# A hybrid decoder step on one core: the weight tiles' high and low parts are made on GpSimd instead of VectorE

## The chip, the cores and the metric

One core of one Trainium2 chip runs the whole program. The metric is the device time of one execution in microseconds (us). The core's engines run side by side, each through its own list of instructions in order: TensorE (PE, with its weight loads shown as PEld), VectorE (DVE), ScalarE (ACT), GpSimd (POOL) and SyncE (SP), which here only issues DMAs. Semaphores order them. A difference of about 0.2% is what a measurement of this kernel can tell from none.

## The reference, cut to what matters

Two layers for 1024 prompt tokens and 8 sample tokens that share the weights, all in float32:

```
h = x
layer 0: xn = rmsnorm(h);  h += (gated DeltaNet, 4 heads | retention, 4 heads)(xn @ w_in_a) @ w_out_a
         xn = rmsnorm(h);  h += relu(xn @ w_up)**2 @ w_down          # D_FF = 4096
layer 1: xn = rmsnorm(h);  h += mLSTM(4 heads)(xn @ w_in_c) @ w_out_c
         xn = rmsnorm(h);  h += relu(xn @ w_up)**2 @ w_down
y = rmsnorm(h)             # and the states of the mixers
```

All products with weights are `[1024 x 128]` slices of a weight matrix against 1032 tokens. To come near float32 with the faster fp32r form of matmul, a matrix W is written as hi + lo, with hi = W rounded to fp32r and lo = W - hi (again fp32r), and so is the activation x. The product is then hi*x_hi + hi*x_lo + lo*x_hi.

## The kernel before, in words

The weights lie in HBM as 204 tiles of 128 x (8 x 128) numbers, in the order of use. SP loads tile t into one of two raw buffers (`w_raw`); it may reload a buffer when `w_split` says that its tile is split. A tile is split into `w_hi` and `w_lo`, also two slots each. PE then computes the tile's product in three token thirds of 344 columns, each into its own PSUM bank `proj`: 8 steps of k and 3 matmuls (hi*hi, hi*lo, lo*hi) for each third, so 24 steps and 72 matmuls for a tile (line 336). DVE drains each third (`drain`) and tells PE through `proj_drained`; PE tells DVE through `proj_full`.

Who splits: DVE, in `split` (lines 692 and 694): one copy with rounding, raw to hi, and one subtraction, raw - hi to lo. Both work on 128 x 1024 numbers. It does so in `refill(t)`, right behind its drain of the last third of tile t, for tile t+2, because then the slot is free. DVE's list is in order, so a refill stands between two pieces of the layer's own work.

The mixers are chains that go back and forth between PE, DVE and ACT. PE fills its time in them with steps of the next projections: `weave` runs, at each named place of a mixer, a fixed number of those steps from a table (`DELTA_FILL`, `RETENTION_FILL`, `MLSTM_FILL`). For a DeltaNet head it is 7 steps at "start", 14, 10 and 8 at the three "conv", 4 at each of two "norm", 12 at "operands", and in the scan one at each place. The order on PE is thus set by hand: if DVE is late at such a place, PE stands still. A tile ends with each 24th step, so in a DeltaNet head tiles end inside "conv k", at the start of "operands", in the scan and at the head's end. In the MLP there is no chain: for 8 "up" tiles DVE does four operations on each third (line 1211: times the norm's scale, into `mlp_t`; 1213: squared relu; 1215: hi; 1216: lo), for 8 "down" tiles one (1226: add to h).

GpSimd has one task before: for the first norm it adds the squares of the thirds (`sq_third`, made by ACT) into `ssq` (line 297, 21 additions of 128 x 344). ACT may make a square only when GpSimd has taken the one before it out of the same place in `sq_third`. In that stage ACT makes two thirds of `x_hi` and DVE the other (line 1254) and all of `x_lo` (line 1255), and PE runs the first tile chunk by chunk as they come (line 353).

Names in the rows: `s` are the mixers' work tiles, `bank` the other five PSUM banks, `mix` the mixers' output, `tail_hi`/`tail_lo` an extra weight tile of an output projection.

Of the kernel before, what the change touches and what calls it, by code (L numbers as in the profile page):

```python
# [32 lines left out]
NT = 3  # L33
# [126 lines left out]
def build(nc, io):  # L160
    with ExitStack() as ctx:
# [43 lines left out]
        eps = place("eps", [P, 4])  # L205
        negea = place("neg_exp_a", [P, 1])
        assert cursor[0] <= nc.sbuf_usable_end, (cursor[0], nc.sbuf_usable_end)
        T_third = place("mlp_t", [P, TT], at=extra)
# [23 lines left out]
        w_loaded = [sem("w_loaded0"), sem("w_loaded1")]  # L232
        w_hi_done, w_split = sem("w_hi_done"), sem("w_split")
        proj_full, proj_drained = sem("proj_full"), sem("proj_drained")
# [53 lines left out]
        @block.gpsimd  # L288
        def _(pool):
            for c in range(1, KC):  # L290
                for tt in range(NT):

                    pool.wait_ge(sq_made, 3 * c + tt + 1)
                    if c > 1:

                        pool.wait_ge(ssq_added, 3 * (c - 2) + tt + 1)
                    nc.gpsimd.tensor_tensor(third(SSQ, tt), third(SSQ, tt), third(SQT, tt), ALU.add).then_inc(ssq_added, 1)


# [360 lines left out]
        def _(v):  # L660
# [19 lines left out]

            def drain(t, tt, f, g=0):

                v.wait_ge(proj_full, 48 * g + 3 * t + tt + 1)
                f(PJ[:, tt, 0:TT], tt).then_inc(proj_drained, 1)

            def split(t, g=0, to=None):

                chunks = KC if to is None else to[0].shape[1]
                hi, lo = to or (w_hi[w_slot(t)], w_lo[w_slot(t)])
                src = raw[t % 2][:, 0:chunks, :]  # L690
                v.wait_ge(w_loaded[t % 2], 128 * g + 16 * (t // 2 + 1))
                nc.vector.tensor_copy(hi[:], src).then_inc(w_hi_done, 1)  # L692
                v.wait_ge(w_hi_done, 16 * g + t + 1)
                tt_(lo[:], src, hi[:].bitcast(F32), ALU.subtract).then_inc(w_split, 1)  # L694

            def refill(t, g=0):

                for layer, tail in enumerate(TAILS):
                    if t == tail - 2:
                        split(tail, 0, tail_w[layer])  # L700
                    if tail - 2 <= t < tail:
                        split(t + 3)
                        return
                if t + 2 < TILES:
                    split(t + 2, g)

# [56 lines left out]
            def residual(t, c, at, number, gain, X):  # L763
                for tt in range(NT):
                    hh = H[:, c, tt * TT:(tt + 1) * TT]
                    drain(t, tt, lambda ps, tt: tt_(hh, hh, ps, ALU.add))  # L766
                    v.wait_ge(proj_drained, 3 * t + tt + 1)
                    norm_chunk(c, at, tt, number, gain, X)
                refill(t)

# [9 lines left out]
            def out_partial(s, layer, t0):  # L780
                for j in range(4):
                    dst = s[PARTIAL[layer][j]]
                    for tt in range(NT):
                        drain(t0 + 1 + j, tt, lambda ps, tt: nc.vector.tensor_copy(third(dst, tt), ps))
                        if tt == NT - 1:
                            refill(t0 + 1 + j)
                        yield

            def out_rest(s, layer, t0, number, gain, X, loads):
                t = t0 + 5  # L790
                before = None
                for at, c in enumerate(ORDER[layer]):
                    v.wait_ge(h_in[c], 16 * loads)
                    for tt in range(NT):
                        hh = H[:, c, tt * TT:(tt + 1) * TT]
                        if c not in PARTIAL[layer]:
                            drain(t, tt, lambda ps, tt: tt_(hh, hh, ps, ALU.add))
                            if tt == NT - 1:
                                refill(t)
# [408 lines left out]
            def mlp(t0, X, Y, number, gain, Xn):  # L1208
                def up(t, c, g=0):
                    for tt in range(NT):  # L1210
                        drain(t, tt, lambda ps, tt: tt_(T_third[:], ps, third(rbc, tt), ALU.mult), g)  # L1211
                        v.wait_ge(proj_drained, 48 * g + 3 * t + tt + 1)
# [4 lines left out]
                    refill(t, g)  # L1217

                v.wait_ge(*n.awaited(rbc_ready))
                with n.loop(GROUPS - 1, {dve_step.name: 2 * NT * KC}) as g:  # L1220
                    for c in range(KC):
                        up(t0 + c, c, g)
                    for c in range(KC):
                        for tt in range(NT):
                            hh = H[:, c, tt * TT:(tt + 1) * TT]
                            drain(t0 + 8 + c, tt, lambda ps, tt: tt_(hh, hh, ps, ALU.add), g)  # L1226
                        refill(t0 + 8 + c, g)
                t1 = t0 + 16 * (GROUPS - 1)
# [13 lines left out]
            last.then_inc(setup_done, 1)  # L1242
            split(0)

# [11 lines left out]

            split(1)
            s = slots[0]
# [9 lines left out]
            v.wait_ge(proj_drained, NT)  # L1268
            refill(0)
            first = projections(s, T_AB, 0, 4)  # L1270
# [46 lines left out]
            all_drained(T_GC)  # L1317
            refill(T_GC)
            first = projections(s, T_C, 0, 6)
# [447 lines left out]
```

## Time and profile before

| | |
|---|---|
| time, median of 3 runs | 2963.07 us (2962.67 to 2967.12) |
| the profiled execution | 2962.67 us, of which the span from first to last instruction is 2960.9 us |
| PE busy | 96% of the span |
| DVE busy | 56% |
| ACT busy | 12% |
| POOL busy | 1%, 25 instructions |
| granted TensorE clock, mean | 0.973 of full speed |

Busy shares are averages over stages with different limits: PE may be nearly always busy and still have all its idle time in stages in which another engine is late. Idle time in brackets behind a row of the timeline is that engine's own, with what ended it. "2.3 <- x" names the last thing waited for.

### The profile page before, as it was taken

Reading aid. Unit: us, or ns where it says so; the run is one execution under the profiler, and the core shown is the slowest. Engines: PE = TensorE matmul, PEld = TensorE weight load, DVE = VectorE, ACT = ScalarE, POOL = GpSimd, SP = SyncE. Lnnn points to the kernel's source line nnn. Section 1 sums busy time; section 2 is a strip of 40 time slices with the busy share of each in tenths; the row PEclk is TensorE's granted clock in tenths of the full one; section 3 lists DMA queues with packets and bytes.
Section 4 is the critical chain, followed back from the end, with each engine's and each line's share of the span. In section 5 each row is a group of like instructions: output and inputs, shape, how many; then the busy total and the mean of one; then the engine's idle time right before and its main releaser. Section 6 shows DMA issues by size and latency. Waiting matters only on the chain.

```text
span 2960.9 us, 42692 instructions
## 1 busy us (share of the span) xinstructions
PE 2838.3 (96%) x17818; PEld 2722.2 (92%) x17818; DVE 1649.1 (56%) x3052; ACT 353.9 (12%) x598; POOL 23.2 (1%) x25
## 2 busy tenths in 40 slices
PE   7999999999999999999999999999999999999997
PEld 6878787889899999999999999998889999999997
DVE  6757657565666436254466545456576345363554
ACT  3212203121231000000001111112130000000001
POOL 3000000000000000000000000000000000000000
PEclk8999999999999999999999999999999999999999
DMA  3100101111121111111112112012211111111111
GB/s 116 37 26 19 37 15 37 50 46 51 58 97 43 45 49 43 50 44 50 43 50 94 51 50 59 29 59 66 81 51 43 51 44 50 44 48 46 50 43 72
DMA packets 42693, 151.12 MB, mean 51 GB/s; under 512 B 5768, under 2 KB 7688, under 8 KB 41488
## 3 DMA queue, kind: packets, MB, share of 16 engines
q1 hardware_dynamic: 30528, 111.20, 11.5%
q10 hardware_dynamic: 11984, 37.22, 3.4%
q8 instruction: 149, 2.44, 0.3%
q14 instruction: 32, 0.26, 0.0%
HBM read 130.32 MB, written 18.08 MB: 50 GB/s over the span
## 4 chain that ended last, share of the span: by engine, by line
PE 76%; DVE 5%; issue 1%; DMA 0%; ACT 0%; DVEq 0%; ACTq 0%; SPq 0%
PE proj L336 67%; PE bank L382 7%; PE bank L369 1%; PE bank L379 1%; DVE x_lo L778 0%; PE bank L588 0%; DVE w_lo L694 0%; PE bank L363 0%; DVE w_hi L692 0%; DVE s L733 0%; DVE h L1368 0%; DVE s L894 0%; DVE s L893 0%; DVE s L892 0%; DMA w_raw<-w_all 0%
## 5 line engine op out<-in xcount | busy, mean ns | idle before, releaser
L336 PE MATMUL proj<-x_hi,w_hi 128*128 128x344 f32 x4788 | 1577.5, 329 | 29.4 <-DVE x_lo L778 7.9
L336 PE MATMUL proj<-x_lo,w_hi 128*128 128x344 f32 x4788 | 1542.7, 322 | 0.0
L336 PE MATMUL proj<-x_hi,w_lo 128*128 128x344 f32 x4788 | 1542.7, 322 | 0.0
L336 PEld LDWEIGHTS proj<-x_hi,w_hi 128*128 128x128 f32 x4788 | 912.8, 191 | 58.9 <-issue 41.8
L336 PEld LDWEIGHTS proj<-x_lo,w_hi 128*128 128x128 f32 x4788 | 913.4, 191 | 2.7 <-issue 1.0
L336 PEld LDWEIGHTS proj<-x_hi,w_lo 128*128 128x128 f32 x4788 | 912.3, 191 | 0.0
L1226 DVE TENSOR_TENSOR h<-h,proj 128x344 f32<-128x344 f32 x144 | 73.9, 513 | 372.2 <-PE proj L336 372.2
L694 DVE TENSOR_TENSOR w_lo<-w_raw,w_hi 128x1024 fp32r<-128x1024 f32 x202 | 247.6, 1226 | 7.0
L1211 DVE TENSOR_TENSOR mlp_t<-proj,rbc 128x344 f32<-128x344 f32 x192 | 99.1, 516 | 257.2 <-PE proj L336 257.2
L382 PE MATMUL bank<-s,s 128*128 128x128 f32 x1408 | 195.3, 284 | 9.1 <-DVE s L953 8.4
L382 PEld LDWEIGHTS bank<-s,s 128*128 128x128 f32 x1408 | 175.3, 196 | 14.8 <-DVE s L953 9.5
L1407 ACT ACTIVATE ssq<-h 128x344 f32<-128x344 f32 x15 | 7.1, 482 | 1293.1 <-DVE h L766 1293.1
L692 DVE CAST w_hi<-w_raw 128x1024 fp32r<-128x1024 f32 x202 | 138.6, 686 | 1.2 <-ACT ssq L1407 0.6
L733 DVE TENSOR_TENSOR s<-proj,rbc 128x344 f32<-128x344 f32 x156 | 78.6, 513 | 100.1 <-PE proj L336 96.9
L1216 DVE TENSOR_TENSOR x_lo<-mlp_u,x_hi 128x344 fp32r<-128x344 f32 x192 | 99.4, 518 | 6.5
L1213 DVE SCALAR_TENSOR_TENSOR mlp_u<-mlp_t 128x344 f32<-128x344 f32 x192 | 99.4, 518 | 6.6
L1215 DVE CAST x_hi<-mlp_u 128x344 fp32r<-128x344 f32 x192 | 65.3, 340 | 6.5
L1407 ACT ACTIVATE sq_third<-h 128x344 f32<-128x344 f32 x105 | 50.8, 484 | 142.8 <-DVE h L766 138.0
L1496 ACT ACTIVATE s<-bank 128x128 f32<-128x128 f32 x64 | 17.8, 277 | 414.2 <-PE bank L382 414.2
L379 PE MATMUL bank<-consts,s 128*128 128x128 f32 x416 | 56.8, 276 | 9.8 <-DVEq L679 4.4
L766 DVE TENSOR_TENSOR h<-h,proj 128x344 f32<-128x344 f32 x48 | 24.6, 512 | 68.9 <-PE proj L336 68.6
L379 PEld LDWEIGHTS bank<-consts,s 128*128 128x128 f32 x416 | 46.3, 141 | 17.0 <-DVEq L679 10.1
(266 smaller groups left out, 1746.2 us busy)
## 6 DMA issues: line engine op xcount, KB each, us to landing
w_raw<-w_all SPq DMA_DIRECT2D x204, 512.0 KB, 3.4
h<-x SPq DMA_DIRECT2D x8, 516.0 KB, 9.6
h<-x ACTq DMA_DIRECT2D x8, 516.0 KB, 5.9
h_spill<-h ACTq DMA_DIRECT2D x8, 516.0 KB, 2.7
h<-h_spill ACTq DMA_DIRECT2D x8, 516.0 KB, 6.3
y<-h ACTq DMA_DIRECT2D x8, 516.0 KB
sample_C<-state_c ACTq DMA_DIRECT2D x4, 1024.0 KB, 4.9
s_state_c<-sample_C ACTq DMA_DIRECT2D x4, 1024.0 KB
```

The lines of the kernel that those rows point to most:

```text
L336: last = nc.tensor.matmul(PJ[:, tt, 0:TT], w[slot][:, k, :], x[:, k, tt * TT:(tt + 1) * TT], start=(at == 0 and j == 0), stop=(at == len(o ...
L379: per_chunk(b, reader, half, lambda o, c: nc.tensor.transpose(o, chunk(src, c), ident))
L382: return nc.tensor.matmul(o, l, r, start=start, stop=stop)
L692: nc.vector.tensor_copy(hi[:], src).then_inc(w_hi_done, 1)
L694: tt_(lo[:], src, hi[:].bitcast(F32), ALU.subtract).then_inc(w_split, 1)
L733: return tt_(third(dst, tt), ps, third(rbc, tt), ALU.mult)
L1211: drain(t, tt, lambda ps, tt: tt_(T_third[:], ps, third(rbc, tt), ALU.mult), g)
L1213: step(stt(U_third[:], T_third[:], 0.0, T_third[:], ALU.max, ALU.mult))
L1215: step(nc.vector.tensor_copy(hi, U_third[:]))
L1216: tt_(lo, U_third[:], hi.bitcast(F32), ALU.subtract).then_inc(x_ready, 1)
L1226: drain(t0 + 8 + c, tt, lambda ps, tt: tt_(hh, hh, ps, ALU.add), g)
L1407: act(third(SQT if at else SSQ, tt), hh, ACT.Square).then_inc(sq_made, 1)
```

## The change

DVE's `split` and `refill` go, with all their calls. GpSimd gets a `split` with the same waits, and a list of its own: tiles 0 and 1 first, then the 21 additions of the first norm, and then all other tiles in order. For tile t it waits until the raw tile has landed and until PE has finished all three thirds of tile t-2 (`proj_full`), which is what made the slot free; it no longer waits for DVE's drain. The rounding to hi is written as a multiplication of raw with a tile of ones (`one`, 128 x 8, repeated over 128 columns), since GpSimd is given a `tensor_tensor` for it; the subtraction stays as it was. Both go through one line each (300 and 303 of the changed kernel). The loops of the MLP on DVE keep their order; only the arithmetic of their semaphore values is written differently. Between the tails the calls stand in two-tile loops (`run`).

```
@@ gpsimd
+            def split(t, i, free, to=None):
+                chunks = KC if to is None else to[0].shape[1]
+                hi, lo = to or (w_hi[w_slot(t)], w_lo[w_slot(t)])
+                src = raw[t % 2][:, 0:chunks, :]
+                pool.wait_ge(w_loaded[t % 2], 16 * i + 16 * (t // 2 + 1))
+                if free is not None:
+                    pool.wait_ge(proj_full, free)
+                nc.gpsimd.tensor_tensor(hi[:], src, one[:, 0:chunks].unsqueeze(2).broadcast_to([P, chunks, P]),
+                                        ALU.mult).then_inc(w_hi_done, 1)
+                pool.wait_ge(w_hi_done, 2 * i + t + 1)
+                nc.gpsimd.tensor_tensor(lo[:], src, hi[:].bitcast(F32), ALU.subtract).then_inc(w_split, 1)
+            def run(t0, t1):
+                with pool.Fori(0, (t1 - t0) // 2) as i:
+                    for t in (t0, t0 + 1):
+                        split(t, i, 6 * i + 3 * t - 3)
+                if (t1 - t0) % 2:
+                    split(t1 - 1, 0, 3 * t1 - 6)
+            nc.gpsimd.memset(one[:], 1.0).then_inc(w_one, 1)
+            pool.wait_ge(w_one, 1)
+            for t in range(2):
+                split(t, 0, None)
             for c in range(1, KC):
                 for tt in range(NT):
...
+            t = 2
+            for layer, tail in enumerate(TAILS):
+                run(t, tail)
+                split(tail, 0, 3 * tail - 3, tail_w[layer])
+                for t in (tail + 1, tail + 2):
+                    split(t, 0, 3 * t - 6)
+                t = tail + 3
+            run(t, TILES)
@@ vector
-            def split(t, g=0, to=None):
...
-                v.wait_ge(w_loaded[t % 2], 128 * g + 16 * (t // 2 + 1))
-                nc.vector.tensor_copy(hi[:], src).then_inc(w_hi_done, 1)
-                v.wait_ge(w_hi_done, 16 * g + t + 1)
-                tt_(lo[:], src, hi[:].bitcast(F32), ALU.subtract).then_inc(w_split, 1)
-            def refill(t, g=0):
...
                 for tt in range(NT):
                     drain(t, tt, f)
-                    if tt == NT - 1:
-                        refill(t)
                     yield
```

GpSimd's list at the start of the program, before; the buffers of `w_raw`, `w_hi` and `w_lo` carry numbers here:

```order
L1747 ISA
L1747 MEMSET const-float32-0.0 128x1
L1747 MEMSET const-float32-1.0 128x1
L1747 MEMSET const-bfloat16-1.0 128x1
L1747 MEMSET const-uint8-127 128x1
L288 UNCONDITIONAL_BRANCH
L297 ISA
L297 TENSOR_TENSOR ssq<-ssq,sq_third 128x344 x21
```

And the same place of the changed kernel:

```order
L289 UNCONDITIONAL_BRANCH
L313 MEMSET one 128x8
L300 ISA
L300 TENSOR_TENSOR w_hi_51<-w_raw_49,one 128x1024
L303 TENSOR_TENSOR w_lo_53<-w_raw_49,w_hi_51 128x1024
L300 TENSOR_TENSOR w_hi_52<-w_raw_50,one 128x1024
L303 TENSOR_TENSOR w_lo_54<-w_raw_50,w_hi_52 128x1024
L325 TENSOR_TENSOR ssq<-ssq,sq_third 128x344 x21
```

Four operations of 128 x 1024 now stand ahead of the first addition.

DVE's list in a DeltaNet head, from the norm of q and k to the first operands, before (`s_4` and `s_5` are q and k, `s_10` and `s_12` their norms' scales):

```order
L876 SCALAR_TENSOR_TENSOR s_4_85<-s_4_85,s_10_91 128x1032
L877 TENSOR_TENSOR s_10_91<-s_4_85,s_7_88 128x1032
L879 TENSOR_TENSOR s_5_86<-s_5_86,s_12_93 128x1032
L880 TENSOR_TENSOR s_14_95<-s_5_86,s_8_89 128x1032
L733 TENSOR_TENSOR s_0_81<-proj,rbc 128x344
L692 CAST w_hi_51<-w_raw_49 128x1024
L694 TENSOR_TENSOR w_lo_53<-w_raw_49,w_hi_51 128x1024
L733 TENSOR_TENSOR s_1_82<-proj,rbc 128x344
L906 TENSOR_TENSOR s_16_97<-bank,s_11_92 128x512 x2
```

And of the changed kernel, where the same lines have numbers that are 10 to 17 higher:

```order
L886 SCALAR_TENSOR_TENSOR s_4_86<-s_4_86,s_10_92 128x1032
L887 TENSOR_TENSOR s_10_92<-s_4_86,s_7_89 128x1032
L889 TENSOR_TENSOR s_5_87<-s_5_87,s_12_94 128x1032
L890 TENSOR_TENSOR s_14_96<-s_5_87,s_8_90 128x1032
L750 TENSOR_TENSOR s_0_82<-proj,rbc 128x344
L750 TENSOR_TENSOR s_1_83<-proj,rbc 128x344
L916 TENSOR_TENSOR s_16_98<-bank,s_11_93 128x512 x2
```

The pair of the refill is gone from DVE's list; GpSimd has it, and starts it when PE ends a tile, which in this stretch is while DVE is at the norm's four operations.

## Rows read from the trace of the kernel before

**Rows 1.** the page: busy time, chain by engine, the two split lines

```profile
PE 2838.3 (96%) x17818; PEld 2722.2 (92%) x17818; DVE 1649.1 (56%) x3052; ACT 353.9 (12%) x598; POOL 23.2 (1%) x25
PE 76%; DVE 5%; issue 1%; DMA 0%; ACT 0%; DVEq 0%; ACTq 0%; SPq 0%
L694 DVE TENSOR_TENSOR w_lo<-w_raw,w_hi 128x1024 fp32r<-128x1024 f32 x202 | 247.6, 1226 | 7.0
L692 DVE CAST w_hi<-w_raw 128x1024 fp32r<-128x1024 f32 x202 | 138.6, 686 | 1.2 <-ACT ssq L1407 0.6
```

**Rows 2.** waits of PE: us in total, times, longest

```profile
PE bank L363 <- DVE ssq L723: 10.8, 3, 4.5
PE bank L369 <- DVE gate_cols L1349: 1.9, 1, 1.9
```

**Rows 3.** timeline of DVE, first stage: start us, duration us, operation

```profile
28.93 3.41 DVE L1255 SCALAR_TENSOR_TENSOR x_lo<-h,vec,x_hi 128x344 fp32r<-128x344 f32 x3
32.27 1.05 DVE L1254 TENSOR_SCALAR x_hi<-h,vec 128x344 fp32r<-128x344 f32 x1
...
35.36 0.38 DVE L1254 TENSOR_SCALAR x_hi<-h,vec 128x344 fp32r<-128x344 f32 x1
35.78 1.55 DVE L1255 SCALAR_TENSOR_TENSOR x_lo<-h,vec,x_hi 128x344 fp32r<-128x344 f32 x3
```

**Rows 4.** GpSimd's additions, by line: ns min/median/max, first and last start

```profile
L297 POOL TENSOR_TENSOR ssq<-ssq,sq_third x21: 923/1187/1200, 11.1 to 33.1; 128x344 f32<-128x344 f32 x21
```

**Rows 5.** the first two loads of w_raw, by tile, 0 to 8.5 us

```profile
L280 SPq DMA_DIRECT2D w_raw<-w_all x1: 442/442/442, 2.9 to 2.9; - x1
...
DMA to landing us min/median/max: 4.2/6.3/8.4
```

**Rows 6.** the MLP: 32 tiles in the chain, two DVE lines

```profile
1272.53 362.69 PE proj L336 x2304
...
L1211 DVE TENSOR_TENSOR mlp_t<-proj,rbc 128x344 f32<-128x344 f32 x192 | 99.1, 516 | 257.2 <-PE proj L336 257.2
L1215 DVE CAST x_hi<-mlp_u 128x344 fp32r<-128x344 f32 x192 | 65.3, 340 | 6.5
```

**Rows 7.** timeline of DVE at a DeltaNet head's end

```profile
336.86 1.23 DVE L1067 TENSOR_TENSOR s<-s,s 128x1032 f32<-128x1032 f32 x1
...
340.61 1.22 DVE L694 TENSOR_TENSOR w_lo<-w_raw,w_hi 128x1024 fp32r<-128x1024 f32 x1
341.75 0.75 DVE L835 TENSOR_SCALAR s<-s,vec 128x1032 f32<-128x1032 f32 x1
```

**Rows 8.** timeline of DVE in the head's norm, and PE behind it

```profile
249.64 1.24 DVE L876 SCALAR_TENSOR_TENSOR s<-s,s 128x1032 f32<-128x1032 f32 x1 [1.62 <-ACT s L1400]
253.45 1.23 DVE L880 TENSOR_TENSOR s<-s,s 128x1032 f32<-128x1032 f32 x1
...
255.27 1.91 PE L379 MATMUL bank<-consts,s 128*128 128x128 f32 x16
```

**Rows 9.** timeline of PE in the head's scan, behind a refill

```profile
308.93 0.49 PE L382 MATMUL bank<-state,s 128*128 128x128 f32 x2 [1.66 <-DVEq L679]
```

**Rows 10.** timeline of PE behind two heads' conv, stage sums behind the second

```profile
370.48 0.53 PE L369 MATMUL bank<-s,consts 128*128 128x344 f32 x1 [2.40 <-ACT s L1397]
...
493.02 0.91 PE L369 MATMUL bank<-s,consts 128*128 128x344 f32 x1 [3.94 <-ACT s L1397]
...
493.00:497.00 4.00, 3.98 (x8) 2.56 (x9) 2.34 (x3) 2.96 (x6) 0.00 (x0) 0.50 0.02 4
```

**Rows 11.** timeline of a retention head: DVE's rope, PE behind it

```profile
662.25 1.23 DVE L894 TENSOR_TENSOR s<-s,s 128x1032 f32<-128x1032 f32 x1
...
667.58 1.97 PE L379 MATMUL bank<-consts,s 128*128 128x128 f32 x16 [1.80 <-DVE s L898]
```

**Rows 12.** timeline of DVE at the end of output projection 0

```profile
900.90 0.57 DVE L719 SCALAR_TENSOR_TENSOR x_lo<-h,vec,x_hi 128x344 fp32r<-128x344 f32 x1
901.39 0.51 DVE L723 TENSOR_TENSOR ssq<-ssq,sq_third 128x344 f32<-128x344 f32 x1
```

More of the change, by code:

```diff
@@ L206, in build @@
         negea = place("neg_exp_a", [P, 1])
+        one = place("one", [P, KC])
         assert cursor[0] <= nc.sbuf_usable_end, (cursor[0], nc.sbuf_usable_end)
@@ L232, in build @@
         w_loaded = [sem("w_loaded0"), sem("w_loaded1")]
-        w_hi_done, w_split = sem("w_hi_done"), sem("w_split")
+        w_one, w_hi_done, w_split = sem("w_one"), sem("w_hi_done"), sem("w_split")
         proj_full, proj_drained = sem("proj_full"), sem("proj_drained")
@@ L679, in tell, with drain @@
                 v.sem_inc(*n.made(sem))
-            def drain(t, tt, f, g=0):
-                v.wait_ge(proj_full, 48 * g + 3 * t + tt + 1)
+            def drain(t, tt, f):
+                v.wait_ge(proj_full, 3 * t + tt + 1)
                 f(PJ[:, tt, 0:TT], tt).then_inc(proj_drained, 1)
-            def split(t, g=0, to=None):
-                chunks = KC if to is None else to[0].shape[1]
-                hi, lo = to or (w_hi[w_slot(t)], w_lo[w_slot(t)])
-                src = raw[t % 2][:, 0:chunks, :]
-                v.wait_ge(w_loaded[t % 2], 128 * g + 16 * (t // 2 + 1))
-                nc.vector.tensor_copy(hi[:], src).then_inc(w_hi_done, 1)
-                v.wait_ge(w_hi_done, 16 * g + t + 1)
-                tt_(lo[:], src, hi[:].bitcast(F32), ALU.subtract).then_inc(w_split, 1)
-            def refill(t, g=0):
[L698 to L705, printed above, removed]
             def vcol(k):
@@ L768, in residual @@
                     norm_chunk(c, at, tt, number, gain, X)
-                refill(t)
             def out_start(layer, X):
@@ L784, in out_partial @@
                         drain(t0 + 1 + j, tt, lambda ps, tt: nc.vector.tensor_copy(third(dst, tt), ps))
-                        if tt == NT - 1:
-                            refill(t0 + 1 + j)
                         yield
@@ L797, in out_rest @@
                             drain(t, tt, lambda ps, tt: tt_(hh, hh, ps, ALU.add))
-                            if tt == NT - 1:
-                                refill(t)
                         else:
@@ L1208, in mlp, with up @@
             def mlp(t0, X, Y, number, gain, Xn):
-                def up(t, c, g=0):
+                def up(t, c):
                     for tt in range(NT):
-                        drain(t, tt, lambda ps, tt: tt_(T_third[:], ps, third(rbc, tt), ALU.mult), g)
-                        v.wait_ge(proj_drained, 48 * g + 3 * t + tt + 1)
+                        drain(t, tt, lambda ps, tt: tt_(T_third[:], ps, third(rbc, tt), ALU.mult))
+                        v.wait_ge(proj_drained, 3 * t + tt + 1)
                         step(stt(U_third[:], T_third[:], 0.0, T_third[:], ALU.max, ALU.mult))
@@ L1216, in up @@
                         tt_(lo, U_third[:], hi.bitcast(F32), ALU.subtract).then_inc(x_ready, 1)
-                    refill(t, g)
                 v.wait_ge(*n.awaited(rbc_ready))
@@ L1221, in mlp @@
                     for c in range(KC):
-                        up(t0 + c, c, g)
+                        up(t0 + 16 * g + c, c)
                     for c in range(KC):
@@ L1225, in mlp @@
                             hh = H[:, c, tt * TT:(tt + 1) * TT]
-                            drain(t0 + 8 + c, tt, lambda ps, tt: tt_(hh, hh, ps, ALU.add), g)
-                        refill(t0 + 8 + c, g)
+                            drain(t0 + 16 * g + 8 + c, tt, lambda ps, tt: tt_(hh, hh, ps, ALU.add))
                 t1 = t0 + 16 * (GROUPS - 1)
@@ L1242, in _ @@
             last.then_inc(setup_done, 1)
-            split(0)
             for c in range(KC):
@@ L1255, in _ @@
                     stt(lo, hh, gain, hi.bitcast(F32), ALU.mult, ALU.subtract).then_inc(x_ready, 1)
-            split(1)
             s = slots[0]
@@ L1268, in _ @@
             v.wait_ge(proj_drained, NT)
-            refill(0)
             first = projections(s, T_AB, 0, 4)
@@ L1317, in _ @@
             all_drained(T_GC)
-            refill(T_GC)
             first = projections(s, T_C, 0, 6)
```

## The prediction, written before the changed kernel ran

> **What bounds the kernel now.** I read the page first: PE is busy for 2838 of 2961 us and makes up 76% of the chain that ended last, DVE 5%; the split costs DVE 247.6 + 138.6 = 386 us in 202 pairs of 1226 + 686 ns [rows 1]. So DVE's busy time is not what ends the program, and taking 386 us off it buys nothing by itself; what counts is the few places at which PE stands still for DVE. The waits of PE name them: norms (`ssq`, 10.8 us in 3 waits), the first weighted gate of layer 1 and others like them [rows 2], the end of the conv stretch of each DeltaNet head [rows 10], its scan [rows 9], and the operands of a retention head [rows 11]. Then I read the timeline around each of these, and last the one stage in which GpSimd works already [rows 3, 4].
>
> That stage holds the price of the change. While GpSimd adds, three of DVE's `x_lo` take 3.41 us; with GpSimd done, three take 1.55, so 0.62 more each. The `x_hi` goes from 0.38 to 1.05, 0.67 more [rows 3]. GpSimd's own addition takes 0.92 at the least, when nobody was ahead of it, and 1.19 in the middle [rows 4]. One operation of each, in turn: they do not run side by side but shut each other out, for about 0.65 us for each GpSimd operation of 344 columns. The two kinds of DVE operation that show it are one with two tensors in SBUF and one with one tensor in SBUF on both sides.
>
> **Step 1: GpSimd's speed.** A split operation has 1024 columns in place of 344. By columns, the time in which it shuts DVE out is 0.65 x 1024/344 = 1.9 us. From below: 0.65, if none of it grew with the columns. From above: the whole of the shortest addition, 0.92 x 1024/344 = 2.75. I take 1.9, since it is the measured quantity scaled by the work. A split then costs a DVE that has such operations queued 3.8 us, against 1.9 (0.69 + 1.23) when it did the refill itself: 1.9 to 2.0 us worse at each place where DVE is the late one. It breaks even at 0.96 us for each operation.
>
> **Step 2: the MLP, nothing.** 32 tiles take 362.69 us, 11.33 each [rows 6]. GpSimd needs two operations of at most 2.75 us and may wait for two of DVE's, so it is done within 8 us; `w_split` comes in time. DVE's work on an up tile is 3 x (0.52 + 0.52 + 0.34 + 0.52) = 5.7 us (two of the four by their rows, the others are of the first one's length) [rows 6], with both blocks 9.5 of 11.33. What hides the block is PE's own tile; that cover is gone at a block of (11.33 - 5.7)/2 = 2.8 us, just above my upper bound. The reloads of `w_raw` go out when GpSimd's split ends, a few us later than now, with more than a tile's time in hand. DVE's drains take one tensor from PSUM, and I count them as free of the block.
>
> **Step 3: the start, +5 us.** GpSimd does the second tile's split ahead of the first addition. Its raw tile is issued at 2.9 and lands 8.4 later, at 11.3 [rows 5]; two operations of 1.9 + 0.3 and one of DVE between them end at 16.2, while the first addition starts at 11.1 now [rows 4]. ACT can run only one chunk of squares ahead of the additions, `x_hi` behind them in its list stops too, and DVE and PE with it. From there the lockstep of 21 additions goes on as before, 5 us later, and PE's second tile waits for the norm that follows. From below 0 (if DVE, which has fewer operations left by then, made it good), from above 2.75 in place of 1.9 twice: +7.
>
> **Step 4: the DeltaNet heads, +19.6 us.** PE ends a tile at four points of a head, and from there GpSimd shuts DVE out twice. Inside conv DVE works without a gap on 1.2 us operations with two tensors in SBUF, and PE stands at its end for 2.40 us already [rows 10]: 4 heads x 2.0 = 8.0. At the head's end the same, DVE runs through 1067, 1068 and the refill straight into the next head's first conv operation [rows 7]: 3 x 2.0 = 6.0 (the fourth is covered by the load of the retention table). In the norm the tile ends just when the four operations 876 to 880 start, at 249.6; they end at 254.7, PE needs them at 255.27 and has not waited [rows 8]. The refill stood behind them, not in front. So 3.8 us of block against 0.6 of slack puts PE's next operation 3.2 later, of which the refill that is gone gives back about 1: 4 x 2.3 = 9.2. In the scan the refill is on the path, PE waits 1.66 for it [rows 9], and DVE's operations there read one tensor from PSUM: 4 x -1.66 = -6.6. Last, PE's clock: behind a wait of 3.94 us the first matmul took 0.91 us and the granted clock of the next 4 us was 0.50 (1.2 of 2.4 GHz), behind one of 2.40 us it took 0.53 [rows 10]; three heads go from about 2.4 to over 4 us of wait. I put 1 us for each, +3.0, since most of the slower fill lies beside DVE's late norm. Together 8.0 + 6.0 + 9.2 - 6.6 + 3.0 = 19.6.
>
> The step rests on which of DVE's operations are shut out. In the trace only operations with SBUF on both sides were beside GpSimd [rows 3]; none with a tensor from PSUM was. The Trainium skill, page "SBUF — State Buffer", section "Who interferes with whom", says that the pair of ports that the two engines share is an exclusive lock, and that a DVE instruction with at most one SBUF input outside the 2-port modes does not contend. Without that rule the four scans would cost 3.8 - 1.66 in place of giving 1.66, and the sum would be 15 us higher.
>
> **Step 5: the other places.** Retention heads: the tile ends inside the rope, where DVE runs until PE, which stands 1.80 us [rows 11]; 3.8 of block, 1.9 of refill gone, about 1 beside drains: +1 for each of the last three, and +2 for the last one's `x_lo` of the mixer, +5. Output projections: twice in each PE waits on a chain of `x_lo` and `ssq` that starts with a refill [rows 12]; the block by hi takes the refill's place, the one by lo (1.9) comes on top: 4 x 1.9 = +7.6. Layer 1's gates: the refill goes, and a copy from PSUM follows: -1.9 [rows 2]. mLSTM heads: tiles end where DVE reads PSUM or has slack: 0.
>
> **Sum.** 5 + 19.6 + 5 + 7.6 - 1.9 = 35.3 us over the profiled execution's 2962.67, which is 0.4 under the median: 2998.
>
> **Rivals.** A: the block is longer than its columns say, the whole operation of 2.75 us. For it: the hand-over has a price that I only infer, and the multiplication by a repeated column is not in the trace. Against: 1.9 explains the rows. It would add 1.7 at each of 17 places, +29: about 3027, and the MLP would be at its edge. B: DVE's slack takes up most: the tiles end at other points than the fill table says, or the gaps move so that one delay hides another. Then the five scans and gates give back what the rest costs: about 2963. Against: conv and norm have no gap. C, the other side: the block hardly grows with the columns. Below 0.96 us an operation it is cheaper than the refill was, and at 0.65 the 11 places in the heads give back 0.6 each, the scans 6.6, the gates 1.9, the output projections about 3; with +1 at the start that is -17: 2946. Against: an operation whose length did not grow with its columns would be unlike every DVE row.
>
> **Chances.** Forecast 0.62, A 0.17, B 0.09, C 0.12. Forecast and A are slower by over 0.2% (5.9 us, what a measurement here tells from none): 0.79. B is within it: 0.09. C faster: 0.12. The range takes in A up to 3030 and cuts off most of C: 2964 to 3030; the forecast's own is 2978 to 3018.
>
> **What would show it.** In the changed profile: operations of GpSimd of 2.2 us alone and near 3 beside DVE; DVE's 1.23 us operations of conv and norm at 3.1 when they meet one, and its PSUM operations unchanged; PE's wait ahead of line 379 of the norm new at about 3 us, in conv 2 more than now; the scan's 1.66 gone; MLP stretches of 362.7 us as before; the first addition at 16. It would be wrong if DVE's operations kept their length beside GpSimd's, or if the MLP's stretches grew.

## The result, and the profile of the changed kernel

The changed kernel takes 3010.97 us (median of 4 runs, 3005.99 to 3012.96) against 2963.16 before (4 runs, 2962.67 to 2967.12): 1.0152 times the time before, 95% interval 1.0140 to 1.0164. It is slower by 48 us. The profiled execution has a span of 3009.5 us; before it was 2960.9, so the two traces differ by 48.6.

The page, with the lines that answer to [rows 1] (busy time and count of each engine, the chain by engine, then line, operation, count | busy us, mean ns):

```profile
PE 2855.5 (95%) x17818; PEld 2734.7 (91%) x17818; DVE 1648.8 (55%) x2644; ACT 353.6 (12%) x598; POOL 943.8 (31%) x434
PE 72%; DVE 5%; issue 3%; POOL 1%; ACT 1%; DMA 0%; DVEq 0%; ACTq 0%; POOLq 0%; SPq 0%
L303 POOL TENSOR_TENSOR w_lo<-w_raw,w_hi 128x1024 fp32r<-128x1024 f32 x202 | 518.3, 2566 | 15.9
L300 POOL TENSOR_TENSOR w_hi<-w_raw,one 128x1024 fp32r<-128x1024 f32 x202 | 393.7, 1949 | 1987.2 <-PE proj L374 1974.3 <-DMA w_raw<-w_all 7.3 <-PE proj L391 5.6
```

DVE has 408 instructions fewer, 386 us of work that is gone, and is still busy for 1648.8 us. What was taken off came back as time in which its other operations were held off, and the profile counts that as busy. Which ones, the view by line shows (ns min/median/max):

```profile
L300 POOL TENSOR_TENSOR w_hi<-w_raw,one x202: 1894/1898/2965, 5.0 to 2967.8; 128x1024 fp32r<-128x1024 f32 x101
L303 POOL TENSOR_TENSOR w_lo<-w_raw,w_hi x202: 2339/2498/4292, 6.9 to 2969.7; 128x1024 fp32r<-128x1024 f32 x101
L1223 DVE SCALAR_TENSOR_TENSOR mlp_u<-mlp_t x192: 516/518/1768, 951.2 to 2900.3; 128x344 f32<-128x344 f32 x192
L1225 DVE CAST x_hi<-mlp_u x192: 339/341/2420, 951.8 to 2902.1; 128x344 fp32r<-128x344 f32 x192
L1221 DVE TENSOR_TENSOR mlp_t<-proj,rbc x192: 506/516/519, 950.6 to 2899.7; 128x344 f32<-128x344 f32 x192
L750 DVE TENSOR_TENSOR s<-proj,rbc x156: 452/516/519, 54.5 to 2085.8; 128x344 f32<-128x344 f32 x156
```

`x_hi` of the MLP (SBUF on both sides) goes from 0.34 to 2.42 us when it meets a `w_lo`; the two lines that read a projection from PSUM never pass 0.52, though 66 of the 192 and 51 of the 156 run beside a GpSimd split, as that starts at the very moment at which they are due. The norm of the first DeltaNet head, where the prediction saw four DVE operations in a row [rows 8] (start us, duration us; in brackets the idle time ahead and what ended it):

```profile
133.10 2.32 POOL L300 TENSOR_TENSOR w_hi<-w_raw,one 128x1024 fp32r<-128x1024 f32 x1 [14.67 <-PE proj L374]
133.70 2.81 DVE L887 TENSOR_TENSOR s<-s,s 128x1032 f32<-128x1032 f32 x1
135.50 3.24 POOL L303 TENSOR_TENSOR w_lo<-w_raw,w_hi 128x1024 fp32r<-128x1024 f32 x1
136.54 3.29 DVE L889 TENSOR_TENSOR s<-s,s 128x1032 f32<-128x1032 f32 x1
139.86 1.23 DVE L890 TENSOR_TENSOR s<-s,s 128x1032 f32<-128x1032 f32 x1
141.15 1.19 PE L417 MATMUL bank<-consts,s 128*128 128x128 f32 x5 [2.94 <-DVE s L890]
```

L887 and L889 are 1.23 us operations: one is held for 1.58, the other for 2.06. GpSimd in turn waits for the DVE operation that runs when it comes (2.32 in place of 1.90). PE, which had waited here neither in the head of [rows 8] nor in this one, stands for 2.94; a wait of 0.34 seven microseconds later, which was for the refill, is gone.

Where the 48.6 us arise, by the start of the same matmul in both traces:

| matmul at (before, us) | place reached | later by (us) | in this stretch |
|---|---|---|---|
| 44.20 | first regular tile | 4.63 | +4.63 |
| 100.06 | behind the gates of layer 0 | 1.25 | -3.38 |
| 124.96 | conv of head 0 | 5.61 | +4.36 |
| 143.60 | behind the norm of head 0 | 9.74 | +4.13 |
| 247.78, 266.42 | conv and norm of head 1 | 12.71, 16.81 | +2.98, +4.09 |
| 370.48, 389.12 | conv and norm of head 2 | 19.51, 23.64 | +2.71, +4.12 |
| 493.02, 513.57 | conv and norm of head 3 | 26.37, 26.94 | +2.73, +0.57 |
| 597.04 | first retention head | 31.03 | +4.09 |
| 855.20 | output projection 0 | 33.54 | +2.51 |
| 902.99 | norm behind it | 39.88 | +6.34 |
| 1652.38 | end of MLP 0 | 38.79 | -1.09 |
| 1724.69 | gates of layer 1 | 36.94 | -1.85 |
| 1803.83 | first mLSTM head | 38.92 | +1.99 |
| 2136.92 | output projection 1 | 40.29 | +1.37 |
| 2240.01 | behind it | 48.44 | +8.15 |
| 2943.57 | MLP 1 | 48.59 | +0.15 |

The second row is a gain. At the gates of layer 0 PE stood behind a refill, first before and then in the changed kernel:

```profile
93.98 2.16 PE L369 MATMUL bank<-gate_rows_a,consts 36*128 36x344 f32 x6 [2.07 <-DVE gate_cols L1287]
```

```profile
96.76 2.00 PE L407 MATMUL bank<-gate_rows_a,consts 36*128 36x344 f32 x6 [0.21 <-DVE gate_cols L1292]
```

The wait is 1.86 shorter, and the granted clock from 96 to 100 us, which was 0.61 before, is 1.00. So most of the 4.63 us of the start are back before the first conv, which then costs 4.4.

At a conv the new wait is not where the old one was. In head 1 of the changed kernel:

```profile
252.85 0.42 PE L374 MATMUL proj<-x_hi,w_hi 128*128 128x344 f32 x1 [3.64 <-DVE s L750]
...
260.50 1.97 PE L407 MATMUL bank<-s,consts 128*128 128x344 f32 x6 [0.69 <-ACT s L1401]
```

and before:

```profile
247.78 1.97 PE L369 MATMUL bank<-s,consts 128*128 128x344 f32 x6 [2.35 <-ACT s L1397]
```

PE waits for a drain of a projection (`L750`). The drain itself is not held off, but it stands in DVE's list behind operations that were. The old wait behind it shrinks from 2.35 to 0.69, so that PE waits 2.0 us more in all.

### The profile page after: what moved, and what is told of

Read it like the earlier page. It is cut to its first block, busy times and chain, and to the rows that moved or that the text cites. A ratio compares the mean times of both kernels' runs of the same rounds, so it can differ in the third digit from the quotient of the medians.

```text
span 3009.5 us, 43237 instructions
## 1 busy us (share of the span) xinstructions
PE 2855.5 (95%) x17818; PEld 2734.7 (91%) x17818; DVE 1648.8 (55%) x2644; ACT 353.6 (12%) x598; POOL 943.8 (31%) x434
## 4 chain that ended last, share of the span: by engine, by line
PE 72%; DVE 5%; issue 3%; POOL 1%; ACT 1%; DMA 0%; DVEq 0%; ACTq 0%; POOLq 0%; SPq 0%
PE proj L374 64%; PE bank L420 6%; PE bank L407 1%; DVE ssq L740 1%; DVE x_lo L736 1%; PE bank L417 0%; DVE s L904 0%; POOL w_lo L303 0%; DVE x_lo L792 0%; POOL w_hi L300 0%; PE bank L401 0%; DVE s L903 0%; PE bank L626 0%; DVE h L1372 0%; DVE s L902 0%
## 5 line engine op out<-in xcount | busy, mean ns | idle before, releaser
L300 POOL TENSOR_TENSOR w_hi<-w_raw,one 128x1024 fp32r<-128x1024 f32 x202 | 393.7, 1949 | 1987.2 <-PE proj L374 1974.3
L303 POOL TENSOR_TENSOR w_lo<-w_raw,w_hi 128x1024 fp32r<-128x1024 f32 x202 | 518.3, 2566 | 15.9
L1235 DVE TENSOR_TENSOR h<-h,proj 128x344 f32<-128x344 f32 x144 | 73.8, 512 | 441.9 <-PE proj L374 441.9
L1225 DVE CAST x_hi<-mlp_u 128x344 fp32r<-128x344 f32 x192 | 198.1, 1032 | 6.6
L1223 DVE SCALAR_TENSOR_TENSOR mlp_u<-mlp_t 128x344 f32<-128x344 f32 x192 | 179.1, 933 | 6.6
L750 DVE TENSOR_TENSOR s<-proj,rbc 128x344 f32<-128x344 f32 x156 | 77.8, 512 | 122.8 <-PE proj L374 120.1
L736 DVE SCALAR_TENSOR_TENSOR x_lo<-h,vec,x_hi 128x344 fp32r<-128x344 f32 x72 | 68.4, 949 | 1.1 <-ACT sq_third L1411 0.2
```

The costliest lines, as they stand in the source:

```text
L300: nc.gpsimd.tensor_tensor(hi[:], src, one[:, 0:chunks].unsqueeze(2).broadcast_to([P, chunks, P]), ALU.mult).then_inc(w_hi_done, 1)
L303: nc.gpsimd.tensor_tensor(lo[:], src, hi[:].bitcast(F32), ALU.subtract).then_inc(w_split, 1)
L736: stt(lo, hh, vcol(gain + c), hi.bitcast(F32), ALU.mult, ALU.subtract).then_inc(x_ready, 1)
L1235: drain(t0 + 16 * g + 8 + c, tt, lambda ps, tt: tt_(hh, hh, ps, ALU.add))
```

## Experiments

Each kernel differs from the changed one only as its diff shows. `BY_DVE` is the set of tiles that DVE splits, with the instructions and at the places of the kernel before; GpSimd splits the others.

```
+ BY_DVE = ...
  # gpsimd
- for t in (t0, t0 + 1): split(t, ...)
+ for t in (t0, t0 + 1) if t not in BY_DVE: split(t, ...)
  # vector: split(t) and refill(t) of the kernel before, at their places
+ if t not in BY_DVE: return
```

This is shortened: where the other engine splits the tile before, each also waits for that split (`w_split`) ahead of its `w_lo`.

### Is the cost local? GpSimd in the MLPs alone

```
+ BY_DVE = set(range(T_MLP0 + 2)) | set(range(T_GC, T_MLP1 + 2))
```

> GpSimd splits only the tiles of the two MLPs (124 of the 202 full tiles: from the third of each MLP to its last); the start, the heads, the gates and both output projections are split by DVE as in the kernel before. Theory (the cost lies only where DVE is the late engine, and the MLPs hide GpSimd's block): the whole difference of 48 us goes, 2963 +- 3 us, and PE's time from the first to the last MLP tile stays at 362.7 us for 32 tiles. Rival (part of the cost is spread over all tiles, by slower operations or by the clock, also in the MLPs): 124/202 of the difference stays, about 2992.

2965.65 us (10 runs), 1.0002 of the time before (0.9992 to 1.0011): nothing is left of the difference, though 124 tiles are still split by GpSimd. 32 tiles of MLP 0 in its chain, start and length:

```profile
1271.72 362.69 PE proj L398 x2304
```

That is the 362.69 of [rows 6]. The hold is there (an `x_hi` of the MLPs still takes up to 2.42 us) and costs nothing, because PE's own tile hides it. In this profile PE is level with before up to the gates of layer 1 (-0.73 us at 1724) and 4 us late behind them with the same instructions and waits; from 1724 on its granted clock is 0.50, 1.2 of 2.4 GHz, for 8 us. By this much one execution can differ from another by the clock alone.

### The start

```
+ BY_DVE = {0, 1}
```

> Only the first two tiles are split by DVE again, where the kernel before splits them; the other tiles by GpSimd. Theory (the second tile's split stands ahead of GpSimd's first addition and moves all that follows): PE's first regular tile comes 4.6 us earlier and stays so, 3011 - 4.6 = 3006.4. Rival (the delay is absorbed, since the first head waits for other things): 3011, no change.

3002.8 us: 8.2 less than the changed kernel, where 4.6 was expected. By position the first regular tile comes 5.0 earlier (-0.39 against before). The other 3 arise later: behind the norms of heads 0 and 1 the delay grows by 2.49 in place of 4.13 and 4.09, as PE's wait in the first is 1.37 in place of 2.94 and its clock stays at 1.00 behind it. Why GpSimd's hold falls better there when all starts 5 us earlier was not tested.

### One place of a DeltaNet head at a time

```
+ BY_DVE = {T_AB + 6, T_AB + 11, T_AB + 17, T_AB + 20}  # conv of head 0, norm of 1, end of 2, scan of 3
```

> All by GpSimd but four tiles, which DVE splits as before: in DeltaNet head 0 the one at the conv boundary, in head 1 the one in the norm, in head 2 the one at the head's end, in head 3 the one in the scan. Theory (each place has its own price, by the prediction's terms and the shifts seen): head 0 about -2.0, head 1 -2.3 (the shift seen there is 4.1, so up to -4), head 2 -2.0, head 3 +1.7 with the wait of 1.66 back in the scan: together -4.6 to -6.5 us, about 3005. Rival (the places share one cost, that a tile's split is late or the clock falls anyway, so one place alone gives nothing): 3011 +- 1.

2998.88 us: -12.1, where -4.6 to -6.5 was expected. By position, against the changed kernel: conv of head 0 -1.7; norm of head 1 -3.2, and -1.6 right behind it; end of head 2, up to the conv of head 3, -2.9. In the scan of head 3 the wait of 1.66 us is back; with the stretch behind it that is +0.7. Together that is -8.7. So the rival (one shared cost) is out, as it expected no change. But the places that were not touched gain too: the norm of head 0 adds 2.48 in place of 4.13, and from there to the conv of head 1 the delay changes by -0.09 in place of +2.98. The prices are thus not independent, and the run does not separate them cleanly. Part of what goes with a delay is a step of about 1.5 us of the clock.

### The output projections

```
+ BY_DVE = set(range(T_OUTA, T_MLP0 + 2)) | set(range(T_OUTC, T_MLP1 + 2))
```

> Whole operations; all by GpSimd but the tiles that are split during the two output projections (11 in each layer), which DVE splits as in the kernel before. Theory (the output projections cost what the shifts show, 6.3 in the first and 7.6 in the second, and not the 3.8 each of the prediction; 5.4 of the second by a tile whose split comes late): -14 us, 2997, and the wait of 5.40 for w_lo gone. By the prediction's own term: -7.6, 3003. Rival (the delay there is one that comes from the heads and shows up here): no change, 3011.

2992.73 us: -18.2 by the medians, -16.4 between the two traces. The norm's wait is what it was, 4.49, in both layers; in layer 1:

```profile
2242.92 1.52 PE L425 MATMUL bank<-ssq,consts 128*128 128x344 f32 x2 [4.49 <-DVE ssq L792]
```

The delay does not grow any more in either (31.66 to 31.80 from 855 to 903, 32.33 to 32.32 from 2137 to 2211, by the positions before), in place of 6.3 and 7.6; that is 13.8. Another 1.8 goes in the last retention heads and 0.8 in the mLSTM heads, where part of these tiles is split. The -7.6 of the prediction is too small by half. What the changed kernel shows there (DVE at two tiles' ends in projection 0, PE behind them; then DVE, GpSimd and PE ahead of projection 1):

```profile
921.23 2.16 DVE L736 SCALAR_TENSOR_TENSOR x_lo<-h,vec,x_hi 128x344 fp32r<-128x344 f32 x1
923.31 2.71 DVE L740 TENSOR_TENSOR ssq<-ssq,sq_third 128x344 f32<-128x344 f32 x1
...
933.98 2.16 DVE L736 SCALAR_TENSOR_TENSOR x_lo<-h,vec,x_hi 128x344 fp32r<-128x344 f32 x1
936.06 2.65 DVE L740 TENSOR_TENSOR ssq<-ssq,sq_third 128x344 f32<-128x344 f32 x1
...
942.87 1.51 PE L401 MATMUL bank<-ssq,consts 128*128 128x344 f32 x2 [9.09 <-DVE ssq L740]
...
2184.27 4.78 DVE L828 TENSOR_TENSOR x_lo<-mix,x_hi 128x344 fp32r<-128x344 f32 x2
2186.18 2.49 POOL L303 TENSOR_TENSOR w_lo<-w_raw,w_hi 128x1024 fp32r<-128x1024 f32 x1
2189.15 0.63 PE L374 MATMUL proj<-x_hi,w_hi 128*128 128x344 f32 x1 [5.40 <-POOL w_lo L303]
```

and the same two places before:

```profile
898.61 0.51 DVE L797 TENSOR_TENSOR h<-h,proj 128x344 f32<-128x344 f32 x1 [0.50 <-PE proj L336]
...
2145.77 0.94 DVE L818 TENSOR_TENSOR x_lo<-mix,x_hi 128x344 fp32r<-128x344 f32 x2
2146.81 0.39 PE L336 MATMUL proj<-x_hi,w_hi 128*128 128x344 f32 x1 [1.73 <-issue]
```

A split holds DVE for 1.6 + 2.1 = 3.7 where the refill took 1.95, and DVE had half a microsecond to spare per tile. So the excess is not paid once at the end: it is carried from tile to tile, and from 918.8 to 941.6 DVE has no gap. The delay grows by 1.75 at the projection's start and by 4.6 at the norm's wait. Ahead of projection 1 PE waits 5.40 where it waited 1.73. The row names GpSimd's `w_lo`, and my expectation took it at its word, a split that is late. The times say otherwise: `w_lo` ends at 2188.67, the second of two `x_lo` at 2189.05, and PE starts 0.10 behind that, as it did before (2146.71 and 2146.81). The two `x_lo` took 0.94 and now 4.78, held by both halves of a split: 3.84 of hold, 3.67 of added wait. It is the same mechanism as elsewhere.

### The same work in more instructions

```
- nc.gpsimd.tensor_tensor(hi[:], src, one...)
+ for k in range(n): nc.gpsimd.tensor_tensor(hi[:, q*k:q*(k+1), :], src[:, q*k:q*(k+1), :], one...)
  # and lo in the same way; q = chunks // n; n = 2, 4 or 8: 512, 256 or 128 columns
```

This is shortened too. With 256 columns each of the four `w_hi` pieces signals that it is done; in all other versions in pieces only the last one does.

> Each split operation of GpSimd is cut into 4 of 256 columns, the same work in 8 instructions. Theory (GpSimd shuts DVE out for the length of one instruction, in proportion to its columns): a 1.23 us operation of DVE beside it grows by about 0.5 us each instead of 1.85 once; over a whole split the sum is no smaller, so the time stays at 3011 or rises by up to 10 us for the added starts of instructions. Rival (a whole instruction's hold does not grow with its columns, about 1.9 each): every place pays four times as much, over 3060. Rival (short holds fit into DVE's gaps): well under 3011.

2963.43 us, 0.9995 of before (0.9985 to 1.0006). The whole loss is gone with the same arithmetic on GpSimd, so my theory (the sum is no smaller) falls, and the rival that short holds fit in is what happened. Gone means balanced: by position this version is still 4.4 us late at the first regular tile, and it makes that good where a refill is gone from PE's path. The norm of head 0 again:

```profile
131.53 4.75 POOL L306 TENSOR_TENSOR w_hi<-w_raw,one 128x256 fp32r<-128x256 f32 x4 [11.36 <-PE proj L403]
132.38 1.30 DVE L953 TENSOR_TENSOR s<-s,s 128x1032 f32<-128x1032 f32 x1 [0.26 <-ACT s L1473]
133.71 1.53 DVE L954 TENSOR_TENSOR s<-s,s 128x1032 f32<-128x1032 f32 x1
```

In these rows the two engines alternate by instruction. Behind each of its 1.23 us operations DVE now lets one short piece through, not a whole operation; it loses 0.07 and 0.30 in place of 1.58 and 2.06, and it is GpSimd that waits (4 pieces in 4.75 us; alone 4 x 0.61).

> Each split operation of GpSimd in 2 pieces of 512 columns. The law read so far: a GpSimd operation holds DVE off for its own length less 0.33 us (1.57 of 1.90, 2.05 of 2.38, 0.28 of 0.61, 0.41 of 0.74), once for each DVE operation that waits, and then lets one DVE operation through. By it a 512 piece takes 1.12 (hi) or 1.36 us (lo) alone and holds 0.79 or 1.03: an x_hi of the MLP that meets it goes from 0.34 to 1.1 or 1.4. In the norm four DVE operations meet four pieces, 3.6 us as with whole operations, in conv fewer meet one; so the time stands between the quarters (2963) and the whole (3011), nearer to the whole: 2985 to 3005. Rival (any cut gives the whole gain back, since it is the queueing of whole operations that costs): 2963 +- 4.

> Each split operation of GpSimd in 8 pieces of 128 columns. By the law (own length less 0.33): a piece takes 0.53 (hi) or 0.59 us (lo) alone and holds 0.20 or 0.26, so DVE loses still less at each operation; but a split takes 16 x 0.56 = 8.9 us alone, and up to 4.1 more where pieces wait for DVE's nine operations of an up tile, 13 against PE's 11.33 for a tile. Theory: in the heads no worse than the quarters (within 3 us), but on the up tiles the split comes late, PE shows waits on w_lo there, and the MLP grows by up to 1.7 us for each of 64 tiles: 2963 to 3070, with the MLP's 362.7 us exceeded. Rival (DVE's operations and the pieces overlap well enough): MLP unchanged, 2960 +- 4.

| columns | GpSimd alone, hi / lo (us) | `x_hi` or `x_lo` held for, hi / lo | own length - hold | time (us) | ratio to before |
|---|---|---|---|---|---|
| 1024 | 1.90 / 2.40 | 1.58 / 2.06 | 0.32 / 0.34 | 3010.97 | 1.0152 (1.0140 to 1.0164) |
| 512 | 1.04 / 1.29 | 0.72 / 1.00 | 0.32 / 0.29 | 2978.22 | 1.0046 (1.0031 to 1.0061) |
| 256 | 0.61 / 0.74 | 0.29 / 0.42 | 0.32 / 0.32 | 2963.43 | 0.9995 (0.9985 to 1.0006) |
| 128 | 0.40 / 0.46 | 0.08 / 0.15 | 0.32 / 0.31 | 2957.07 | 0.9975 (0.9965 to 0.9986) |

The lengths alone are medians; for the `w_lo` of 1024 columns, which often meets DVE, the commonest (2.40 in 54 of 202). The holds of 1024 columns are those of the norm above. The others come from the MLP's `x_hi` (0.34 us alone) and `x_lo` (0.52 alone): with 512 columns the longest `x_hi` met a `w_hi` piece and the longest `x_lo` a `w_lo` piece; with 256 and 128 the `x_hi` fall into three groups of about a third each, free, behind a `w_hi` piece (the median) and behind a `w_lo` piece (the maximum). With 512, 256 and 128 columns (ns min/median/max):

```profile
L1291 DVE CAST x_hi<-mlp_u x192: 339/340/1062, 914.6 to 2865.5; 128x344 fp32r<-128x344 f32 x192
L1292 DVE TENSOR_TENSOR x_lo<-mlp_u,x_hi x192: 516/518/1518, 915.0 to 2866.6; 128x344 fp32r<-128x344 f32 x192
L314 POOL TENSOR_TENSOR w_lo<-w_raw,w_hi x404: 1259/1293/3202, 7.2 to 2935.6; 128x512 fp32r<-128x512 f32 x135
```

```profile
L1289 DVE CAST x_hi<-mlp_u x192: 339/632/761, 908.9 to 2851.5; 128x344 fp32r<-128x344 f32 x192
L306 POOL TENSOR_TENSOR w_hi<-w_raw,one x808: 606/614/2657, 4.9 to 2920.1; 128x256 fp32r<-128x256 f32 x162
```

```profile
L1291 DVE CAST x_hi<-mlp_u x192: 339/420/486, 899.4 to 2840.8; 128x344 fp32r<-128x344 f32 x192
L306 POOL TENSOR_TENSOR w_hi<-w_raw,one x1616: 388/400/2446, 5.0 to 2910.4; 128x128 fp32r<-128x128 f32 x180
```

The law stands over a factor of eight in size: a GpSimd operation holds DVE off for its own length less 0.32 us (0.29 to 0.34). The length is the one that the profile lists; pieces of 128 columns that follow each other start every 0.36 and 0.42 us, 0.04 less than their lengths. So cutting helps twice. Less is held in all (per split 3.6 us with 1024 columns, 1.8 with 128), and, the larger part, a chain of DVE operations meets only as many pieces as it has operations. The halves suggest that the second part is the larger: 512 columns still hold 2 x (0.72 + 1.00) = 3.4 us per split, and yet 33 of the 48 us are gone. I had expected 2985 to 3005 there, since I let all four pieces meet the chain of the norm; three did (0.72, 0.73 and 0.96), the wait was 1.70, and no clock step followed it. With 128 columns the MLP did not grow either (32 tiles in 362.66 us), so my fear for it was wrong.

### Both together, and too far

> Pieces of 256 columns, and the first two tiles split by DVE as before. Theory: the start's 2.8 us that the quarters still lose come back, and the scans' and retention heads' gains stay: 2963.4 - 2.8 to -4.4 = 2960 +- 2, faster than the kernel before by 0.1%. Rival (the gain is taken up by the next wait or by the clock): 2963.4.

2958.04 us, 0.9975 (0.9963 to 0.9986): -5.4 by the medians. By position 4.2 are gained at the first regular tile, but most of it is lost again on the way: the two profiled executions end only 1.2 us apart. That this step alone pays is thus less sure than the medians say.

> Pieces of 128 columns, and the first two tiles split by DVE as in the kernel before. In the quarters the same edit gave 5.4 us (2963.4 to 2958.0). Theory (GpSimd's 16 pieces for each of the first two tiles are what the start loses, 6.6 us at PE's first regular tile; a 128 piece holds DVE off for 0.07 or 0.13 us, so nothing else changes): 2957.1 - 5 to -6.6 = 2951 +- 2, faster than the kernel before by 0.4%. Rival (the first head takes up part of it, as PE waits there for other things): 2955.

2945.86 us (5 runs), 0.9940 of before (0.9927 to 0.9953). This version beats both kernels, by 18 us and by 65. Against `pieces_of_128` it is -11.2, twice what was expected; but the runs of that one spread over 10 us (2951.17 to 2961.05), and from its profiled execution to this one's it is -6.1. Its busy times:

```profile
PE 2831.6 (96%) x17818; PEld 2718.3 (92%) x17818; DVE 1382.3 (47%) x2648; ACT 353.7 (12%) x598; POOL 1518.5 (52%) x3250
```

DVE's busy time has fallen by 267 us now, and what the change was for shows: PE no longer waits in the scan (1.66, [rows 9]) or in the rope (1.80, [rows 11]), and its idle time in gaps of over 0.3 us is 78.9 us for 89.4.

```
+ for c, e in halves: nc.gpsimd.tensor_tensor(hi[:, c, e:e+64], src[:, c, e:e+64], one...)  # 16 + 16 pieces
```

> Pieces of 64 columns, 16 for w_hi and 16 for w_lo, and the first two tiles split by DVE. By the lengths of 1024, 512, 256 and 128 columns (1.90, 1.04, 0.61, 0.40 for w_hi; 2.38, 1.27, 0.74, 0.46 for w_lo) such a piece takes 0.29 or 0.32 us alone; less 0.33 there is no hold left. Theory (hold = own length - 0.33, nothing below that): DVE's operations keep their length (0.34 and 0.52 in the MLP), DVE's busy time falls by some 45 us more, to 1330, and the time is 2949 +- 3, a little under that with 128 columns. Rival (each piece still costs DVE a hand-over of some 0.1 us, and there are twice as many): DVE's operations at 0.1 over their length more often, 2953 to 2960. If GpSimd's 32 pieces took over 11.33 us beside DVE, the MLP would grow.

2959.55 us (12 runs), 0.9982 (0.9973 to 0.9991): 14 us worse than 128 columns by the medians, 9.6 between the two traces. The time lies in the rival's range (2953 to 2960), but its reason is at most a small part. DVE's operations are free, but for `mlp_u`, the first behind a PSUM operation, which still loses 0.1, and the MLP hides that (32 tiles in 362.65 us). The split itself now comes too late. Waits of PE (us in all, times, longest):

```profile
PE proj L404 <- POOL w_lo L313: 31.0, 8, 9.5
```

DVE by line, and the timeline ahead of the longest of these waits:

```profile
L1288 DVE SCALAR_TENSOR_TENSOR mlp_u<-mlp_t x192: 516/610/668, 903.6 to 2843.6; 128x344 f32<-128x344 f32 x192
L1290 DVE CAST x_hi<-mlp_u x192: 339/341/346, 904.3 to 2844.3; 128x344 fp32r<-128x344 f32 x192
```

```profile
2042.26 4.53 POOL L313 TENSOR_TENSOR tail_lo<-w_raw,tail_hi 128x64 fp32r<-128x64 f32 x16
...
2050.95 7.90 POOL L313 TENSOR_TENSOR w_lo<-w_raw,w_hi 128x64 fp32r<-128x64 f32 x16
2058.90 0.66 PE L404 MATMUL proj<-x_hi,w_hi 128*128 128x344 f32 x1 [9.54 <-POOL w_lo L313]
```

Here the releaser is the one named: the last piece ends at 2058.85, 0.05 ahead of PE. Beside a busy DVE 16 pieces take 7.9 us where they take 4.5 alone, presumably since each may have to wait for one of DVE's operations.

## Why the prediction came out as it did, step by step

The forecast was slower, 2998 us in a range of 2964 to 3030; it is slower, at 3011. The hold, the MLP and the gates of layer 1 came out near their size, the output projections cost twice their term, and the DeltaNet stretch came near its term partly by luck.

**Step 1, the hold: right.** Taken at 1.9 for each operation; measured 1.58 and 2.06, 1.82 on average, and not the 2.75 of rival A nor the 0.65 of rival C. B (slack takes up most) is out by the time. That it scales with the columns was an approximation that happened to fit: the hold is the length less 0.32, and the two kinds of operation differ. The rule that the forecast leaned on, "SBUF — State Buffer", section "Who interferes with whom" of the Trainium skill, held: the PSUM lines above stay at 0.52 us. Without it the sum would have been 15 us higher.

**Step 2, the MLP: right.** 32 tiles in the changed kernel's MLP 1, start and length:

```profile
2627.69 362.66 PE proj L374 x2304
```

**Step 3, the start: right where it was priced** (+4.63 for +5; the first addition starts at 15.6 for 16), short in what follows: taken back, it gives 8.2, of which 3 lie in the first two heads.

**Step 4, the DeltaNet heads: mechanism right, 24.0 for 19.6, and a gain left out.** The delay grows by 22.3 from the first tile to the norm of head 3, and the scan behind that takes 1.66 off: 20.7. That this is so near 19.6 is luck. The stretch holds the gates of layer 0, which give 3.4 back and for which the prediction has no term, though it has one for those of layer 1. Without them the heads cost 24.0. The scans' waits of 1.66 are gone. Conv with the head's end, less the scan, is +2.7 to +3.0 a head, by my terms 2.3; the conv of head 0 is +4.4 for 2.0. In head 1 DVE is 8.5 us late at the head's last two operations and 12.7 late behind conv, 4.2 more for the 4.0 of two holds. PE's waits grow by only 2.2 there, since its own matmuls also take longer, and at the matmul of [rows 10], where I had over 4 us of wait, it waits less than before. The norm is the term that was mis-sized: +4.1 in three heads for 2.3. Of that 2.6 are the waits (2.94 for 0.34): the refill that is gone gives back 0.34 and not 1. The rest is the clock, which I had put at 1 us for a whole head. The four microseconds from 142, right behind the wait, and the same stretch before (columns: PE, PEld, DVE, ACT and POOL busy with counts, then granted clock, DMA share, GB/s):

```profile
142.00:146.00 4.00, 4.00 (x26) 4.00 (x25) 3.05 (x5) 0.00 (x0) 0.00 (x0) 0.65 0.02 4
```

```profile
133.00:137.00 4.00, 4.00 (x37) 3.84 (x36) 4.00 (x7) 0.00 (x0) 0.00 (x0) 1.00 0.38 130
```

A clock of 0.65 in place of 1.00 for 4 us is 1.4 us of matmul work. In head 3 the norm costs 0.57 and not 4.1; there the clock was at 0.50 before as well [rows 10].

**Step 5, retention heads: the sum about right, the places not.** +5 predicted, +8.3 measured (4.09 + 2.51 in the table, and the 1.66 of head 3's scan, which lies in that stretch). I had counted the first of them as covered by the load of the retention table. PE's wait there went from 3.32 to 8.32. The split at head 3's end makes the first rope operation 1.9 us later in spite of the load, and the next tile is split inside the rope, where its halves hold two operations for 1.10 and 2.02. The other three cost less than I thought.

**Step 5, output projections: the step that failed.** +7.6 predicted; the changed kernel shows 6.3 and 8.2, and giving these tiles back to DVE took 13.8 off inside the projections. The step priced each split alone, 1.9 at two places in each projection. Three of the four came near that (1.75 at the start of projection 0, 1.65 and 1.5 in projection 1). What the runs showed in place of the rest is a hold carried from tile to tile by a DVE with 0.5 us to spare (the norm's wait 9.09 for 4.49), and one place ahead of projection 1, two `x_lo` that both meet a half of a split, at the full 3.8 with no refill to give back.

**Step 5, gates: right, and given back.** The wait of 1.94 is gone (-1.85 at 1724), but some 70 us on the clock falls further than it did (PE's part of the stage sums: us, busy, granted clock; the changed kernel, then the one before):

```profile
1831.00:1835.00 4.00, 4.00 (x17) 0.50 0.01 4
1835.00:1839.00 4.00, 4.00 (x19) 0.65 0.00 0
```

```profile
1792.00:1796.00 4.00, 4.00 (x32) 0.94 0.02 4
1796.00:1800.00 4.00, 4.00 (x19) 0.63 0.00 0
```

The two traces differ by 48.6 and the sum was 35.3. Of the 13.3 between them 6.9 are the output projections, 3.3 the retention heads, 1.1 the DeltaNet stretch (4.4 in the heads less 3.4 at the gates of layer 0), 2.0 the gates' gain that did not stay, 1.4 the mLSTM heads (put at 0), less 0.4 at the start and 1.1 in MLP 0. What decides when PE's clock falls these runs do not settle; `pool_in_mlp_only` shows only that the same instructions can meet a lower clock in another execution.

## What to carry to other kernels

When two engines shut each other out of SBUF, the price is not the sum of what is moved but, at each place where the second engine is late, one hold for each of its waiting operations; so ask how many such operations stand in a row ahead of the engine that sets the end. Moving elementwise work to GpSimd paid here in short instructions (128 columns, 0.4 us, hold 0.1), and it lost again once the cut made the moved work itself late (64 columns). A sum that comes out near should still be read place by place: here a gain of 3.4 us without a term hid that the heads cost 4.4 more than theirs. Busy time does not show the loss: DVE was rid of 386 us of work and its busy time stayed.

## What the runs showed of the hardware

- The hold is the GpSimd operation's own length less 0.32 us, for 128 to 1024 columns, whether it reads one full tensor or two. What part of an instruction those 0.32 us are, no run tells.
- The two engines take turns by instruction wherever the rows above show both with work: DVE waits for the operation that runs, GpSimd for the DVE operation that runs (4 pieces in 4.75 us, 2.32 for 1.90).
- GpSimd's length is a start of 0.19 us and 1.67 ns a column for `w_hi` (0.40, 0.61, 1.04, 1.90), 2.17 ns a column for `w_lo` over its whole range (0.46 to 2.40).
- A DVE operation held off counts as busy: the same work on DVE took 1648.8 us with 1024 columns, 1565.0 with 512, 1462.8 with 256, 1377.6 with 128.
- The length of the DVE operation doesn't matter: a 128x8 one of 0.22 us takes 2.24 when it is the one that meets a split:

```profile
115.04 3.39 POOL L303 TENSOR_TENSOR w_lo<-w_raw,w_hi 128x1024 fp32r<-128x1024 f32 x1
116.22 2.24 DVE L851 SCALAR_TENSOR_TENSOR s<-vec,s 128x8 f32<-128x8 f32 x1
```
